# A decoder layer on eight cores: the order of work in a step of the middle stage

## The diff under test

In TensorE's step the transposes now follow the scores, then come the sums, then the triples; the sums are one step earlier (of the unit of three steps ago, not four). In ScalarE's step the turn's copy or the exponential comes first, then the copy of the transposes, of the unit of two steps ago (not three), then the copy of a finished dilation-4 group out of `o_acc`, one step earlier. VectorE's merging of a finished dilation-16 group moves from the start of the step five behind to the end of the step three behind.

```diff
--- before.py
+++ after.py
@@ -1472,17 +1472,6 @@
 
             def attention():
                 for s in range(STEPS_ALL):
-                    x = unit(s - 5, 16)
-                    if x and x.last:
-
-                        dve.wait_ge(pv_done, x.u + 1)
-                        if x.r == 3:
-                            dve.wait_ge(parity_set, 2)
-                        group = o_acc.rearrange("p (r c) -> p r c", c=P)
-                        dve.tensor_scalar(o16_even[:], group[:, :, 0:HD], even[:, 0:1], None, ALU.mult).then_inc(even_kept, 1)
-                        dve.wait_ge(even_kept, x.group - 3)
-                        dve.scalar_tensor_tensor(o16[:, x.r - 3:x.r + 1, 0:HD], group[:, :, HD:], even[:, 1:2], o16_even[:],
-                                                 ALU.mult, ALU.add).then_inc(sums16_read, 1)
                     x, bank = unit(s), score[:, s % 2]
                     if s < len(items) and not by_scalar(s):
                         dve.wait_ge(score_full, s + 1)
@@ -1539,6 +1528,17 @@
                     if s == LAST + 5:
                         join_last(1)
                     memory(s)
+                    x = unit(s - 3, 16)
+                    if x and x.last:
+
+                        dve.wait_ge(pv_done, x.u + 1)
+                        if x.r == 3:
+                            dve.wait_ge(parity_set, 2)
+                        group = o_acc.rearrange("p (r c) -> p r c", c=P)
+                        dve.tensor_scalar(o16_even[:], group[:, :, 0:HD], even[:, 0:1], None, ALU.mult).then_inc(even_kept, 1)
+                        dve.wait_ge(even_kept, x.group - 3)
+                        dve.scalar_tensor_tensor(o16[:, x.r - 3:x.r + 1, 0:HD], group[:, :, HD:], even[:, 1:2], o16_even[:],
+                                                 ALU.mult, ALU.add).then_inc(sums16_read, 1)
                     yield
 
             def differences(u, lev):
@@ -1793,25 +1793,6 @@
 
             def attention():
                 for s in range(STEPS_ALL):
-                    x = unit(s - 5)
-                    if x and x.dilation == 4 and x.last:
-                        act.wait_ge(pv_done, x.u + 1)
-
-                        for half in range(2):
-                            at = slice(half * HD, (half + 1) * HD)
-                            last = act.activation(o4[at, x.r, :, 0:HD],
-                                                  o_acc[at].rearrange("p (k e) -> p k e", k=4)[:, :, at], ACT.Copy)
-                        last.then_inc(sums_read, 1)
-                    x = unit(s - 3)
-                    if x:
-
-                        act.wait_ge(pt_full, x.u + 1)
-                        act.wait_ge(pv_done, max(x.u - 3, 0))
-                        if x.keys == 2 * P:
-                            last = act.activation(pt_sb[:, x.ring], pt[:, 0:x.keys].rearrange("p (c k) -> p c k", c=2), ACT.Copy)
-                        for c, (lo, hi) in enumerate(x.chunks if x.keys < 2 * P else []):
-                            last = act.activation(pt_sb[0:hi - lo, x.ring, c], pt[0:hi - lo, c * P:(c + 1) * P], ACT.Copy)
-                        last.then_inc(pt_read, 1)
                     if by_scalar(s):
                         n = items[s][1]
                         act.wait_ge(score_full, s + 1)
@@ -1822,6 +1803,25 @@
                         act.wait_ge(score_read, reads(s))
                         act.activation(p_sb[:, x.ring, 0:x.keys], p_sb[:, x.ring, 0:x.keys], ACT.Exp, scale=-1.0,
                                        bias=least_of, accum_out=sum_of).then_inc(weighed, 1)
+                    x = unit(s - 2)
+                    if x:
+
+                        act.wait_ge(pt_full, x.u + 1)
+                        act.wait_ge(pv_done, max(x.u - 3, 0))
+                        if x.keys == 2 * P:
+                            last = act.activation(pt_sb[:, x.ring], pt[:, 0:x.keys].rearrange("p (c k) -> p c k", c=2), ACT.Copy)
+                        for c, (lo, hi) in enumerate(x.chunks if x.keys < 2 * P else []):
+                            last = act.activation(pt_sb[0:hi - lo, x.ring, c], pt[0:hi - lo, c * P:(c + 1) * P], ACT.Copy)
+                        last.then_inc(pt_read, 1)
+                    x = unit(s - 4)
+                    if x and x.dilation == 4 and x.last:
+                        act.wait_ge(pv_done, x.u + 1)
+
+                        for half in range(2):
+                            at = slice(half * HD, (half + 1) * HD)
+                            last = act.activation(o4[at, x.r, :, 0:HD],
+                                                  o_acc[at].rearrange("p (k e) -> p k e", k=4)[:, :, at], ACT.Copy)
+                        last.then_inc(sums_read, 1)
                     if s in SHARE:
                         share(SHARE.index(s))
                     memory(s)
@@ -1962,12 +1962,12 @@
                 for s in range(STEPS_ALL):
                     if s < len(items):
                         scores(s).then_inc(score_full, 1)
+                    if unit(s - 2):
+                        transposes(unit(s - 2))
+                    if unit(s - 3):
+                        sums(unit(s - 3))
                     for j in triples_at(s):
                         project(j)
-                    if unit(s - 4):
-                        sums(unit(s - 4))
-                    if unit(s - 2):
-                        transposes(unit(s - 2))
                     yield
 
             def recurrence(u):
```

## What the kernel has to compute

```python
z = rms_norm(x, norm1_g) @ w_in                   # qa, ka, va, qh, fh, ih, gh
for window, dilation in ((128, 1), (512, 4), (2048, 16)):
    s = einsum('bdhnqe,bdhnke->bdhnqk', qb, kx) / sqrt(64) + bias
    o = softmax(s) @ vx                           # with its log-sum-exp
ya = sum(softmax(lses) * outs)                    # the three branches joined
yh = rms_norm(hgrn2_recurrence(qh, fh, ih, lb)) * silu(gh)
x = x + concat([ya, yh]) @ w_out
km, vm = split(rms_norm(mem) @ w_mkv)             # keys and values of the memory
x = x + softmax(rms_norm(h @ w_mq) @ km.T) @ vm @ w_mo
x = x + square(relu(rms_norm(x) @ w_ff1)) @ w_ff2
```

## Baseline

| | before |
|---|---|
| median of 3 runs | 863.32 us |
| the profiled execution's own time | 865.4 us |
| its span, slowest core | 863.6 us (cores 850.3 to 863.6) |
| TensorE busy (matmul) | 821.7 us, 95% |
| VectorE busy | 517.5 us, 60% |
| ScalarE busy | 454.3 us, 53% |
| granted TensorE clock by core | 0.989 to 0.995 |

### One profiled run, no edit

How to read it: one execution, slowest core, us unless ns; L and a number is a source line. 1 busy time by engine, 2 the same in 40 slices (tenths; PEclk the granted TensorE clock), 3 DMA queues, 4 the chain that set the end, 5 groups by cost and what they waited for, 6 DMA issues and landing times. The chain is left out here.

```text
span 863.6 us, 12444 instructions; the slowest of 8 cores (850.3 to 863.6 us)
## 1 busy us (share of the span) xinstructions
PE 821.7 (95%) x4570; PEld 692.3 (80%) x4570; DVE 517.5 (60%) x935; ACT 454.3 (53%) x774; POOL 72.4 (8%) x91
## 2 busy tenths in 40 slices
PE   4999989999999999999979999988999999999998
PEld 2888977888888888888868766777877988989896
DVE  4566655726764476626467667584776575646362
ACT  3665354546654576554346774653563564545350
POOL 1000100002000110200044152010000000000000
PEclk9999999999999999999999999989999999999999
DMA  8966267364443444224389688549442356465551
GB/s 261 276 207 194 86 198 233 124 207 158 153 153 118 162 148 161 83 98 165 103 190 236 169 210 247 158 146 270 149 169 98 114 186 227 158 206 184 197 194 49
DMA packets 43164, 147.76 MB, mean 171 GB/s; under 512 B 10208, under 2 KB 10592, under 8 KB 32992
## 3 DMA queue, kind: packets, MB, share of 16 engines
q1 hardware_dynamic: 37632, 137.00, 50.7%
q10 hardware_dynamic: 5472, 9.96, 3.1%
HBM read 134.85 MB, written 12.09 MB: 170 GB/s over the span
## 5 line engine op out<-in xcount | busy, mean ns | idle before, releaser
L2400 DVE TENSOR_TENSOR fin_w_lo<-raw,fin_w_hi 128x2048 fp32r<-128x2048 f32 x42 | 95.8, 2290 | 65.0 <-ACT fin_w_hi L2310 65.0
L2310 ACT ACTIVATE fin_w_hi<-raw 128x2048 fp32r<-128x2048 f32 x42 | 79.9, 1910 | 49.4 <-DMA raw<-in_w_ff 37.8
L818 PE MATMUL ctx_acc<-ctx_w_hi,keep_a_hi 128*128 128x512 f32 x208 | 83.1, 399 | 14.9 <-DVE ctx_w_lo L663 10.4
L645 DVE TENSOR_TENSOR ctx_w_lo<-raw,ctx_w_hi 128x2048 fp32r<-128x2048 f32 x27 | 61.8, 2287 | 57.2 <-ACT ctx_w_hi L485 57.2
L818 PE MATMUL ctx_acc<-ctx_w_hi,keep_a_lo 128*128 128x512 f32 x208 | 82.8, 398 | 0.0
L818 PE MATMUL ctx_acc<-ctx_w_lo,keep_a_hi 128*128 128x512 f32 x208 | 82.7, 397 | 0.0
L818 PE MATMUL ctx_acc<-ctx_w_hi,ctx_a_hi 128*128 128x512 f32 x200 | 77.9, 389 | 0.0
L818 PE MATMUL ctx_acc<-ctx_w_hi,ctx_a_lo 128*128 128x512 f32 x200 | 77.8, 389 | 0.0
L818 PE MATMUL ctx_acc<-ctx_w_lo,ctx_a_hi 128*128 128x512 f32 x200 | 77.8, 389 | 0.0
L2693 PE MATMUL fin_acc<-fin_a_hi,fin_w_hi 128*128 128x256 f32 x240 | 67.3, 280 | 0.9 <-ACT fin_z L2378 0.9
L2693 PE MATMUL fin_acc<-fin_a_hi,fin_w_lo 128*128 128x256 f32 x240 | 67.0, 279 | 0.0
(11 more groups left out here) (332 smaller groups left out, 1959.8 us busy)
## 6 DMA issues: line engine op xcount, KB each, us to landing
raw<-in_w_in SPq DMA_DIRECT2D x36, 1024.0 KB, 5.9
raw<-in_w_ff SPq DMA_DIRECT2D x32, 1024.0 KB, 5.8
keep_y<-in_x_rows SPq DMA_DIRECT2D x16, 512.0 KB, 7.9
ctx_x_t<-in_x_t SPq DMA_DIRECT2D x15, 512.0 KB, 7.0
mix_m_w_raw<-in_w_mkv SPq DMA_DIRECT2D x14, 512.0 KB, 7.1
raw<-k_rows SPq DMA_DIRECT2D x23, 256.0 KB, 4.9
mix_v<-v_rows SPq DMA_DIRECT2D x20, 256.0 KB, 6.7
k_rows<-keep_v ACTq DMA_DIRECT2D x16, 256.0 KB, 3.1
```

The lines of the kernel that those rows point to most:

```text
L645: dve.tensor_tensor(w_lo[c % 2][half], raw[:, half], w_hi[c % 2][half].bitcast(F32), ALU.subtract).then_inc(w_ready[half], 1)
L818: mm = pe.matmul(out, left, right, start=(k == 0 and j == 0), stop=(k == KT - 1 and j == 2))
L2310: act.activation(w_hi[:, c % 2, half], raw[:, half], ACT.Copy).then_inc(w_hi_ready[half], 1)
L2400: dve.tensor_tensor(w_lo[:, c % 2, half], raw[:, half], w_hi[:, c % 2, half].bitcast(F32), ALU.subtract).then_inc(w_ready[half], 1)
```

## Measured

The kernel now needs 1.4% more time.

| | before | after |
|---|---|---|
| median of 10 runs each | 861.97 us (859.14 to 900.48) | 873.67 us (872.03 to 888.49) |
| the profiled execution's own time | 865.4 us | 873.3 us |
| its span, slowest core | 863.6 us | 871.5 us (cores 863.1 to 871.5) |
| TensorE busy (matmul) | 821.7 us | 824.6 us |
| ratio after to before | | 1.0138, 95% interval 1.012 to 1.0155 |

The kernel became slower by 1.4%, about 12 us.

The account below looks back on a forecast made before the run. The prediction took TensorE to bound the middle stage. About 4 us lost to waits, less 2.5 us gained, made 1.5 us slower: 864.5 us forecast, range 858 to 870.

Parts of the forecast that it names:

- 9.2 us of idle time to give: Middle stage, 442 to 574 us: TensorE is busy 122.83 of 132.00 us, so at most 9.2 us could be won.
- The gain of some 2 us: TensorE's 3.6 us of waits for ScalarE's copy of the transposes: the new order may return half, say 2 us.
- The gain of 0.5 us at the stage's end: End of the middle stage: the shorter pipeline ends its last sums ahead of the last triples, gaining 0.5 us.
- the chain from scores to the copy's end: One step's scores, minimum, exponential and ScalarE's copy: 1.8 us, read from one place, which the next step's transposes now need.
- ten waits of 0.3 us: Attention units following each other without triples or recurrence: TensorE has about 1.5 us of work and waits some 0.3 us, ten times.
- four output copies of 0.2 us: Output copies that now gate the sums of the next group: four, each costing TensorE 0.2 us.
- the wait is hidden where triples lie between: Steps with triples or the recurrence between: TensorE has over 2 us of its own work, which hides the 1.8 us.
- more when VectorE is late: Attention units without triples or recurrence between: TensorE's wait of some 0.3 us grows when VectorE is late; no size given.
- the dilation-16 steps stay slack: Dilation-16 steps of the middle stage: they alternate with turns and were expected to stay slack; no loss was counted there.
- the 1.5 us of the sum: Whole kernel: about 4 us lost less 2.5 us gained makes it 1.5 us slower, 0.2% of the whole.

## Looking back

### Why the prediction was wrong

The main cause of the 12 us: TensorE waits, in its program order, for ScalarE's copy of the transposes, which the change put behind the exponential of the newest scores, and the triples (three 128x512 products each, which wait for none of this) that used to run during this wait now stand behind it. These waits, together with one for VectorE's merge of a group that cannot be told from them after the change, grew from 6.8 us in 9 to 13.6 us in 17, and the middle stage from 135.3 to 146.9 us. In the changed kernel, undoing either half removes the loss: with the triples ahead again two executions took 861.27 and 863.20 us, and with ScalarE's copies ahead again the ratio to the kernel before was 1.0019 (0.9995 to 1.0043), against 1.0138 for the full change.

With the lags of the kernel before (copy three steps behind the scores, sums four) either half costs alone. All six kernels, with TensorE's waits for the copy or the merge on the slowest core and the median length of the stage:

| kernel | waits, us (times) | stage, us |
|---|---|---|
| before | 6.8 (9) | 135.3 |
| the full change | 13.6 (17) | 146.9 |
| the full change, triples ahead again | 5.8 (7) | 135.4 |
| the full change, ScalarE's copies ahead again | 5.6 (9) | 136.05 |
| before, with TensorE's order alone changed | 12.7 (17) | 144.3 |
| before, with ScalarE's order alone changed | 18.6 (25) | 148.6 |

VectorE's moved merge and the shorter lags stand in the two kernels without the loss and are missing in the last two, which have it, so neither is its cause by itself.

Point by point:

- That TensorE bounds the stage and has only 9.2 us of idle time to give was right as a ceiling on a gain. It says nothing of a loss, which has no such ceiling.
- The gain of some 2 us, from copies that no longer queue behind other ScalarE work, did not come. The copies queue behind an exponential that itself waits for VectorE; ScalarE's waits for the minimum rose from 37.2 to 53.3 us in the stage.
- The gain of 0.5 us at the stage's end did not come either. From the last scores to the next stage it is 9.6 us after 9.4.
- That the chain from scores to the copy's end takes 1.8 us and now closes a loop was right, in mechanism and length. The trace after shows 1.86 us from scores to the sums that need the copy.
- The step that failed is the size of the loss, ten waits of 0.3 us and four output copies of 0.2 us, about 4 us. By name there are 17 waits for the copy, 0.8 us each on average, where the kernel before has 8, and the stage lost 11.6 us. The 0.3 us took 1.5 us of TensorE's own work as cover for the 1.8 us chain. Where a turn (a transposition of rows of K or Q) stands among the units, a step has no sums or no transposes, and in the place read from the trace after the change only 1.04 us were there, so that the wait was 0.81 us. The output copies cost next to nothing, one wait of 0.2 us. The three phases of attention lost 7.7, 2.25 and 2.5 us.
- That the wait is hidden where triples lie between failed when VectorE was late. In the dilation-1 phase after the change, VectorE was in the recurrence's gating (from 565.28, 1.13 us) when these scores came, and the transposes idled 0.73 us, a full round of triples notwithstanding. The prediction said "more when VectorE is late" but had read the chain where it was prompt.

```profile
564.70 0.59 PE L1909 MATMUL mix_score<-mix_k_t,mix_q 128*128 128x256 f32 x2
...
566.33 0.42 DVE L1491 CUSTOM_DVE_ANT_0 mix_p_sb<-mix_score,mix_v 128x256 f32<-128x256 f32 x1
...
567.81 0.41 PE L1931 MATMUL mix_pt<-ident_sb,mix_p_sb 128*128 128x128 f32 x2 [0.73 <-ACT mix_pt_sb L1812]
```

- That the dilation-16 steps stay slack was right mostly, not wholly. On the one core with a full granted clock in that phase it took 54.5 us after 53.7. The longest wait of all lies there, 2.8 us. VectorE did the memory's keys and the merge of a group first, which is some 1.8 us of it; then came the minimum, the exponential, and only then the copy that TensorE stood waiting for, about 1 us more. With ScalarE's copies ahead again the sums there waited 2.0 us.
- Waits were not all of the loss, and the prediction counted only waits. At a full clock the phases give 52.0 - 44.9, 54.5 - 53.7, 28.7 - 26.2 and 9.6 - 9.4 us, together 10.6 us. Of this some 7 us are idle time of TensorE and some 3 us longer busy time: on core 0, at a granted clock of 1.00 both times, the dilation-4 phase went from 40.23 to 43.09 us busy. One reason to suspect is that the records of successive matmuls overlap (two products of a triple start at 442.62 and 442.85 and last 0.39 and 0.40 us), so that every wait that cuts such a row loses an overlap. This was not measured by itself.
- A slip that decides nothing: 863.32 us and the 1.5 us of the sum make 864.8, and 864.5 was said.
- The clock was not in the prediction at all. The rows show it, 2.9 us into the stage, before and after, both on core 3. Columns: window, its length, busy time (count) of PE, PEld, DVE, ACT and POOL, granted clock, DMA share, GB/s.

```profile
436.70:439.70 3.00, 1.81 (x11) 1.36 (x12) 2.96 (x10) 2.47 (x9) 1.29 (x2) 1.00 0.92 156
439.70:442.70 3.00, 3.00 (x25) 2.87 (x24) 2.48 (x10) 1.82 (x7) 1.74 (x3) 1.00 0.83 208
```

```profile
446.00:449.00 3.00, 1.17 (x9) 0.96 (x10) 2.96 (x10) 1.99 (x8) 1.30 (x2) 1.00 1.00 287
449.00:452.00 3.00, 3.00 (x14) 2.59 (x13) 1.33 (x6) 1.11 (x4) 1.29 (x2) 0.53 1.04 389
```

TensorE was busy for 1.17 of 3 us instead of 1.81, and in the next 3 us the granted clock was 0.53, near the lower of its two levels (1.2 of 2.4 GHz). A 128x512 product took 0.63 us there and 0.40 elsewhere. The Trainium skill (TensorE: Matmul & The Clock Gate, "What's actually happening") says that a monitor gates the clock by how busy the engine has been. These rows agree, and so do most cores: at this place 7 of 8 cores had the dip after the change and 1 of 8 before. Core 0 after the change does not fit as simply; it was busy for 0.66 of 3 us and kept 1.00 in the next 3. The size is small: the medians of the stage differ by 11.6 us and the phases at a full clock by 10.6, which leaves about 1 us for the clock.

That each engine takes its list in order, which makes the copy wait behind the exponential, the timeline shows: the transposes ended at 455.68, ScalarE was idle until 455.91, and did not take the copy. The Trainium skill (PSUM — Partial Sum Buffer, "Engine vs sequencer instructions") calls ScalarE's and VectorE's queues strict FIFO and has TensorE's matmuls start in program order, and the trace agrees.

The shorter lags, which both undoing runs keep, gained a little in the dilation-16 phase: with ScalarE's copies ahead it took 52.5 us at a full clock, after 53.7 before, and with the triples ahead 52.4 us although every core was at 0.97 there, where cores at 0.97 took 55.1 to 55.3 before. The shorter lags alone, with both old orders, were not run.

### What to carry to other kernels

In a software pipeline over in-order engines, write down for each consumer the chain that ends in it and the consumer engine's own work between the chain's start and the wait; the wait is about the difference (here 1.86 - 1.04 us, and 0.81 us idle), and it must be counted in the poorest step, with the other engines late, not in a typical one. Work that waits for nothing, such as these triples, belongs directly ahead of the instruction that waits, not behind it. On a helper engine, do first what the bottleneck engine waits for with inputs already there, here the copy, and only then what must wait for a third engine, here the exponential.

### What the runs showed of the hardware

Cores of one execution, with the same program, differ in their granted clock over a phase, and the time differs with it. The dilation-16 phase of the kernel before took 53.7 to 53.8 us on the five cores at 1.00 and 55.1 to 55.3 on the three at 0.97; after the change it took 54.5 on the one core at 1.00 and 55.9 to 56.1 on the seven at 0.97. There a dip cost about 1.5 us. In the dilation-4 phase after the change it was less: 52.0 us on the core at 1.00, 52.3 to 53.3 on the six at 0.97.

The dips do not simply follow the loss. With the triples put back ahead all 8 cores were at 0.97 in the dilation-16 phase and the stage lost 0.1 us; with ScalarE's order alone changed all 8 were at 1.00 there and the stage was the longest of all.
